# A 64-byte strip instead of 32 bytes between the weight tiles and the activation tiles

## The edit

The strip in front of hh grows from 8 to 16 fp32 elements per partition. Everything that is allocated behind it moves up by 32 bytes: hh, hl, the small tiles, and the work area with all that lies in it. The activation tiles then begin 64 bytes past a multiple of 128. The tiles in front of the strip (raw, w_hi, w_lo, x, big) stay where they are. No instruction is added, taken away or put in another order.

```diff
         c_sum = sb("compressed_sum", [P, 2, NT * HU], where=s9)
         s9.close()
-        sb("_apart_from_weight_rows", [P, 8])
+        sb("_apart_from_weight_rows", [P, 16])
         hh = sb("hh", [P, KC, T], F32R)
         hl = sb("hl", [P, KC, T], F32R)
```

## The computation

```python
# first block
z = rmsnorm(x, attn_norm_g) @ w_in                       # 1024 -> 3428
...                                                      # two attention branches, gated
x = x + merged @ w_out
x = x + jnp.square(jax.nn.relu(rmsnorm(x, mlp_norm_g) @ w_ff1)) @ w_ff2   # 1024 -> 4096 -> 1024
# second block, two layers (window attention, then compressed and selected attention)
hn = rms_norm(h, attn_norm[layer])
h = h + mixer(hn, ...)
gate, up = jnp.split(rms_norm(h, ffn_norm[layer]) @ ffn_w_gu[layer], 2, axis=-1)          # 2 x 2816
h = h + (silu(gate) * up) @ ffn_w_down[layer]
return rms_norm(h, final_norm)
```

## The kernel as it stood

| what | value |
|---|---|
| median of three runs | 972.17 us (972.1 to 972.38) |
| profiled execution, its own time | 972.95 us |
| span of its profile | 971.1 us |
| TensorE matmul (PE) busy | 956.4 us, 98%, 8078 instructions |
| TensorE weight load (PEld) busy | 930.2 us, 96% |
| VectorE (DVE) busy | 690.4 us, 71% |
| ScalarE (ACT) busy | 555.0 us, 57% |
| GpSimd (POOL) busy | 180.1 us, 19% |
| mean granted TensorE clock | 0.997 of full speed |
| HBM read | 158.67 MB, 166 GB/s over the span |
| TensorE in the chain of work that ended last | 89% of the span |

### Profiler output for the unedited kernel

The page is one execution under the profiler, slowest core; times in us unless marked ns, Lnnn a source line. Parts: engine busy times, 40 slices in busy tenths (PEclk is TensorE's granted clock), DMA queues, the critical chain, the costliest instruction groups (busy, mean ns, idle before and its releaser), DMA issues.

```text
span 971.1 us, 21737 instructions
## 1 busy us (share of the span) xinstructions
PE 956.4 (98%) x8078; PEld 930.2 (96%) x8078; DVE 690.4 (71%) x1310; ACT 555.0 (57%) x1059; POOL 180.1 (19%) x214
## 2 busy tenths in 40 slices
PE   9999999999999999999999999999999999999997
PEld 8899989999999999999999999999989999999885
DVE  6799979787765557888677675577787867667543
ACT  6576775466663436867544554457784754454442
POOL 8000000634434443000112121120200011111000
PEclk9999999999999999999999999999999999999999
DMA  9835325556565557434766658683162466763651
GB/s 279 215 99 174 131 88 174 174 176 197 192 212 178 186 186 187 136 87 134 212 175 191 184 164 226 196 200 114 56 204 80 135 192 179 196 187 119 207 183 55
DMA packets 206192, 161.80 MB, mean 167 GB/s; under 512 B 8703, under 2 KB 193636, under 8 KB 206118
## 3 DMA queue, kind: packets, MB, share of 16 engines
q1 hardware_dynamic: 202816, 153.83, 52.5%
q0 software_dynamic: 2880, 6.59, 3.5%
q10 hardware_dynamic: 422, 0.37, 0.1%
HBM read 158.67 MB, written 2.10 MB: 166 GB/s over the span
## 4 chain that ended last, share of the span: by engine, by line
PE 89%; DVE 5%; ACT 3%; issue 1%; DMA 1%; DVEq 0%; SPq 0%; ACTq 0%
PE bank L673 26%; PE bank L675 25%; PE bank L674 25%; PE bank L996 3%; DVE w_lo L2090 2%; PE bank L984 2%; ACT work L1646 1%; PE bank L965 1%; PE bank L966 1%; ACT w_hi L1448 1%; PE bank L787 1%; PE bank L968 1%; DVE work L2306 1%; DMA work<-x_in 1%; PE bank L893 1%
## 5 line engine op out<-in xcount | busy, mean ns | idle before, releaser
L2090 DVE TENSOR_TENSOR w_lo<-raw,w_hi 128x1024 fp32r<-128x1024 f32 (+2 forms) x302 | 358.6, 1192 | 172.8 <-ACT w_hi L1448 170.4
L673 PE MATMUL bank<-hh,w_hi 128*128 128x256 f32 x1360 | 383.8, 282 | 0.7 <-ACT work L1609 0.4
L675 PE MATMUL bank<-hh,w_lo 128*128 128x256 f32 x1360 | 380.4, 280 | 0.0
L674 PE MATMUL bank<-hl,w_hi 128*128 128x256 f32 x1360 | 380.3, 280 | 0.0
L1448 ACT ACTIVATE w_hi<-raw 128x1024 fp32r<-128x1024 f32 (+2 forms) x302 | 302.7, 1020 | 121.9 <-PE bank L675 120.8
L673 PEld LDWEIGHTS bank<-hh,w_hi 128*128 128x128 f32 x1360 | 255.8, 188 | 2.2 <-issue 1.5
L674 PEld LDWEIGHTS bank<-hl,w_hi 128*128 128x128 f32 x1360 | 255.9, 188 | 0.2
L675 PEld LDWEIGHTS bank<-hh,w_lo 128*128 128x128 f32 x1360 | 255.8, 188 | 0.0
L3064 POOL TENSOR_TENSOR hidl<-work,hidh 128x256 f32 (+1 forms) x76 | 82.2, 1081 | 339.6 <-ACT hidh L1759 339.6
L673 PE MATMUL bank<-hidh,w_hi 128*128 128x256 f32 x496 | 138.7, 280 | 0.0
L675 PE MATMUL bank<-hidh,w_lo 128*128 128x256 f32 x496 | 138.7, 280 | 0.0
(11 more groups left out here) (364 smaller groups left out, 1301.9 us busy)
## 6 DMA issues: line engine op xcount, KB each, us to landing
raw<-ffn_w_gu_in SPq DMA_DIRECT2D x88, 512.0 KB, 5.0
raw<-w_ff_in SPq DMA_DIRECT2D x64, 512.0 KB, 4.2
raw<-w_in_in SPq DMA_DIRECT2D x24, 512.0 KB, 6.0
raw<-ffn_w_down_in SPq DMA_DIRECT2D x44, 256.0 KB, 3.4
raw<-b_w_in_in SPq DMA_DIRECT2D x14, 512.0 KB, 6.4
raw<-ffn_w_down_in SPq DMA_DIRECT2D x16, 384.0 KB, 4.5
raw<-a_w_qkv_in SPq DMA_DIRECT2D x10, 512.0 KB, 4.6
raw<-ffn_w_down_in SPq DMA_DIRECT2D x16, 320.0 KB, 3.5
```

What stands on the lines that cost most here:

```text
L673: pe.matmul(o, ah, bh, start=start, stop=False)
L674: pe.matmul(o, ah, bl, start=False, stop=False)
L675: return pe.matmul(o, al, bh, start=False, stop=stop)
L2090: dve.tensor_tensor(tile_view(w_lo, n), raw_view(n), tile_view(w_hi, n).bitcast(F32), ALU.subtract)\
```

## Expected

TensorE was taken to bound the kernel, its matmuls covering 956.37 of 971 us. Nothing on the path was removed or added, so the sum was 972.2 us plus nothing; the forecast was 972.0 us, range 966 to 976.

## Timing with the edit

Change in run time: +0.55%.

The kernel with the strip of 64 bytes takes 977.93 us (median of four runs, 977.22 to 978.88), beside 972.27 us of the kernel before. The ratio is 1.0055, with an interval of 1.0043 to 1.0067: it is slower by 0.55%, 5.7 us. The profiled execution took 977.37 us, its span is 975.5 us, 4.4 us longer than before.

A forecast was written before the change was run, and what follows sets the result against it.

The forecast's parts named there:

- the band of 0.2%: Whole kernel: 1.9 us; leaving it needs the 116.0 ns to move by about 0.25 ns over the large matmuls.
- The way to the other side: Large matmuls: 64 bytes bring both reads back into step, 1 ns more on some 7000, 979 us; slower had chance 0.20.
- two kinds of matmul compared to rule a disturbance out: Large stretches against last down projection: 0.453 and 0.455 ns a column; rates should differ if loads and moving columns disturbed each other.
- durations read in place of distances: Attention scores, both operands at the same offset: 282 ns beside 280, no sign that the relative offset matters.
- A smaller slip: Large stretches: 431 matmuls in 50 us, 116.0 ns each, 9.3 ns above 106.7 at 2.4 GHz that address conflicts might explain.

## Looking back

### Why the prediction was wrong

The prediction was no change, 972.0 us in a range of 966 to 976, and the kernel became slower by 0.55%, to 977.93 us.

**The main cause.** Each of the matmuls that move 256 columns of an activation pair starts 117.8 ns after the one before it instead of 116.7 ns, in most of the kernel, because the moving tile now lies 64 bytes (modulo 128) from the weight tile that is loaded beside it, and no longer 32. Moving the weight tiles by 32 bytes as well, so that the two are 32 apart again while every activation tile stays where the change put it (modulo 128), brought 116.6 ns and 973.56 us. Moving the activation pair hh and hl (the inputs of most products) alone gave 117.8 ns where they move, 116.6 ns in most of the stretches that move the hidden pair hidh and hidl, and 976.54 us. With the strip of 64 bytes and only 64 of the 128 weight columns loaded in most of these matmuls the distance was 116.8 ns and the time 972.22 us. 1.1 ns on 6144 matmuls would be 6.8 us. The profiled execution shows less, 4.4 us: it won 1.5 us back in one stretch, where it ran at 113.3 ns and the kernel before at 117.7, and the kernel before was at 117.7 ns in another stretch too. About 0.9 of the 4.4 us are a longer stay at half clock at the start and not the distance; the kernel with both sides moved had that stay too, and still a span of 971.5 us.

**What held.** TensorE bounds the kernel, and the change can act only through the rate of the matmuls: the other engines' busy times agree within 0.3 us. It was named, too, how little leaves the band of 0.2%: a shift of the distance by some 0.25 ns (0.31 ns, if the 1.9 us fall on 6144 matmuls), and it shifted by 1.1. The way to the other side that was described (64 bytes bring moving reads and weight reads back into step, 1 ns more on some 7000 matmuls, 979 us) is what happened in its size and in its lever, the relative offset; it was only given a chance of 0.20.

**The step that failed: two kinds of matmul compared to rule a disturbance out.** The prediction argued that a column costs the same where activations move past loaded weights (0.453 ns) and where weights move past loaded activations (0.455 ns, with half as many loads per column), and that the two should differ if loads and columns disturbed each other. But both are measured with the two tiles 32 bytes apart, and one offset can't tell how another behaves. At other offsets the two do differ: in the kernel without a strip, where the offset is 0, 256 columns take 120.0 ns (0.469 ns a column), which is longer than before, and 512 take 227.1 ns (0.444), which is shorter than before. That they cost the same was a coincidence of this offset. With the disturbance ruled out, the change was put at nothing, and it measured 1.1 ns a matmul.

**The step that failed beside it: durations read in place of distances.** The attention scores, whose operands both lie in the work area behind the strip and so 0 bytes apart (modulo 128), were compared by their duration, 282 ns beside 280, and taken as no sign that the offset matters. The distance was there to be read in the trace of before. Its timeline, in one batch of scores (start us, duration us):

```profile
708.06 0.28 PE L965 MATMUL bank<-kh,qs 128*128 128x256 f32 x1
708.18 0.28 PE L966 MATMUL bank<-kl,qs 128*128 128x256 f32 x1
...
709.86 0.28 PE L966 MATMUL bank<-kl,qs 128*128 128x256 f32 x1
```

15 distances take 1.80 us, 120.0 ns, 3.3 more than in most projections of the same trace. That is the very distance that the kernel without a strip shows in all its long stretches, and the scores, whose two operands are always shifted together, stay at 119 to 120 ns on average in every kernel measured here. So the trace of before held a sign that the offset matters, though not a proof, since its own projections also run at 117.7 ns in places; what it could not show is whether 64 bytes are like 0 or like 32.

**A smaller slip.** 50 us divided by the count of a window gave 116.0 ns; the count holds matmuls that began before the window, and start times give 116.7.

The Trainium skill, "TensorE: Matmul & The Clock Gate", section "Step-by-step: what each phase is for", says that TensorE has two independent read ports and that "Loading the next tile's weights doesn't steal SBUF read bandwidth from the running matmul". These runs differ: the distance of the running matmuls went from 116.7 to 117.8 and 120.0 ns with the offset between the moving tile and the loaded one (32, 64 and 0 bytes), and at 64 bytes halving the loads (from 189 to 134 ns) shortened it from 117.8 to 116.8 ns; the measurement decides.

**What stays open.** That the two reads hinder each other is argued from the offset and from the halved loads; which of them waits for the other, and why 64 bytes cost 1.1 ns and 0 or 96 cost 3.3, was not found. Nor what makes the same addresses run at different distances: 117.8 or 113.3 ns at 64 bytes, 116.7 or 117.7 at 32, and, with hh and hl moved alone, 120.0 ns at 32 bytes from 279 to 302 us. In the traces the rhythm changes at a border between tiles or at an interruption of the stream, but other interruptions left it as it was. That the offset counts modulo 128 was not tested: by the sizes of the tiles, the offsets measured here are the same modulo 512. And halved loads leave 116.7 ns, so a part of the distance that neither offset nor load length explains remains.

### What to carry to other kernels

Where TensorE runs without a gap, the address of the moving tile relative to the loaded one is a parameter like any other, in steps as small as 32 bytes: measure it at several values rather than argue it, because here 32 bytes were the best of 0, 32, 64 and 96, and neither a larger strip nor one that is a rounder number was better. To see such an effect, take the distance from start to start in stretches without gaps, and in several of them, since one stretch can run at another distance than the rest; durations and busy shares hide it. To find which neighbour makes it, move both operands by the same amount, and one tile alone.

### What was not expected of the hardware

- The distance has a period of more than 64 bytes in the offset between moving and loaded tile: 120.0 ns at 0, 116.7 at 32, 117.8 at 64 and 120.0 at 96 in the long stretches, for 989.21, 972.27, 977.93 and 991.01 us.
- With 512 moving columns of weights the order is another: 226.8 ns on average with the activation tiles at 0 bytes, 233.3 at 32 and at 64, 234.3 at 96.
- At the same addresses the stream can hold several rhythms: at 64 bytes 117.8 ns in most of the changed kernel and 113.3 ns from 326 to 373 us; at 32 bytes 116.7 ns in most of the kernel before and 117.7 ns from 165 to 188 us. If all 6144 matmuls held 113.3 ns, that would be some 20 us less than before (3.4 ns each), an estimate that no run here tried.
- Halving the weight load, and the output with it, shortened nothing at 32 bytes (116.7 ns) and took 1.0 ns off at 64 bytes.
